# Half of a 31-tap depthwise convolution split over ScalarE and GpSimd, in a two-block model kernel

## The edit

The convolution of channel tile 1 leaves VectorE. ScalarE makes the product of each shifted row with its tap's weight (`tap_products`), in steps 3 to 10 of its own program, into one of four buffers; GpSimd adds them up, 30 adds in a chain. VectorE keeps the 31 taps of tile 0, now one behind the other, and the short convolution's four taps follow each other without long taps between. The numbers of taps in each step change. The means of pool tile 0 move from step 10 to behind step 13, and GpSimd's window sums of pool tile 1 get buffers of their own, so that they no longer wait for those means.

```diff
@@ -270,7 +266,8 @@
         cg = place(4, T2)
         plp = place(2, POOL_PAD + T2)
 
-        pool_sums = (pls[:, 0, :], pls[:, 1, :])
+        pool_sums = ((pls[:, 0, :], pls[:, 1, :]), (cu[:, 1, 0:POOL_PAD + T2], cxp))
+        products = (bvt, bgt, cg[:, 2, :], cg[:, 3, :])
@@ -448,6 +445,13 @@
             pool.dma_start(pwt, t["convb_pw_w_2"].rearrange("(k p) (m n) -> p k m n", p=P, n=P)
                            ).then_inc(S["pw_in"], 16)
 
+            for k in range(1, DW_K):
+                pool.wait_ge(S["prod_ready"], k + 1)
+                if k > 1:
+                    pool.wait_ge(S["prod_used"], k - 1)
+                nc.gpsimd.tensor_tensor(dwo[:, 1, :], dwo[:, 1, :], products[k % 4][:, 0:SEQ], ALU.add
+                                        ).then_inc(S["prod_used"], 1)
+            pool.wait_ge(S["prod_used"], DW_K - 1)
 
             steps = Steps(pool, S["pool_own"])
             steps.base = Lin(GROUPS)
@@ -456,9 +460,7 @@
             pool.wait_ge(S["xc_ready"], 4)
             for j in range(2):
                 pool.wait_ge(S["acc_read"], M_IN2 + 9 + j)
-                if j:
-                    pool.wait_ge(S["pool_ready"], 1)
-                (a, b), u = pool_sums, plp[:, j, :]
+                (a, b), u = pool_sums[j], plp[:, j, :]
                 steps.mark(add(a[:, 1:n], u[:, 1:n], u[:, 0:n - 1], ALU.add))
                 steps.mark(add(b[:, 3:n], a[:, 3:n], a[:, 1:n - 2], ALU.add))
@@ -833,7 +835,8 @@
                 if n == 12:
 
                     pe.wait_ge(S["rga_ready"], 4)
-                    pe.wait_ge(S["dw_ready"], 2)
+                    pe.wait_ge(S["dw_ready"], 1)
+                    pe.wait_ge(S["prod_used"], DW_K - 1)
                     for i, (c0, cn) in enumerate(TOKENS1):
                         for j in range(2):
@@ -1232,6 +1235,19 @@
                     m2 = rtmp[:, 4 * (j % 2) + 3, :]
                     ac(m2, m2, ACT.Sqrt).then_inc(S["mu_ready"], 1)
 
+            def tap_products(k0, k1):
+
+                for k in range(k0, k1):
+                    src = cu[:, 1, DW_K - 1 - k + META:DW_K - 1 - k + T2]
+                    w = par[:, C_DWW + 2 * DW_K - 1 - k:C_DWW + 2 * DW_K - k]
+                    if k == 0:
+                        ac(dwo[:, 1, :], src, ACT.Identity, scale=w, bias=par[:, C_DWB + 1:C_DWB + 2]
+                           ).then_inc(S["prod_ready"], 1)
+                        continue
+                    if k > 4:
+                        act.wait_ge(S["prod_used"], k - 4)
+                    ac(products[k % 4][:, 0:SEQ], src, ACT.Copy, scale=w).then_inc(S["prod_ready"], 1)
+
             def gelus(j0):
                 act.wait_ge(S["acc_read"], M_IN2 + 12 + j0)
                 for j in (j0, j0 + 1):
@@ -1244,6 +1260,8 @@
                     ac(b_hi[:, 4 + j, 0:SEQ], xc[:, j, META:T2], ACT.Copy).then_inc(S["yh_ready"], 1)
 
 
+            PRODUCTS = {3: (0, 5), 4: (5, 9), 5: (9, 13), 6: (13, 17), 7: (17, 20), 8: (20, 24), 9: (24, 28),
+                        10: (28, 31)}
             for n in range(14):
                 if n:
                     hi(Lin(U_IN2 + n + 2))
@@ -1254,6 +1272,10 @@
                     gate_roots((0, 1))
                 if n in GATE_STEPS:
                     gate_sigmoids(GATE_STEPS.index(n))
+                if n in PRODUCTS:
+                    if n == 3:
+                        act.wait_ge(S["cu_ready"], 1)
+                    tap_products(*PRODUCTS[n])
                 if n == 7:
                     gate_exps((0, 1))
@@ -1766,42 +1788,32 @@
             dve.wait_ge(S["rr_ready"], 3)
 
 
-            taps = ([(0, k) for k in range(8)] + [(1, k) for k in range(4)]
-                    + [(j, k + 8 - 4 * j) for k in range(23) for j in range(2)] + [(1, k) for k in range(27, DW_K)])
-            assert sorted(taps) == [(j, k) for j in range(2) for k in range(DW_K)], taps
-            last = [0, 0]
-
-            def long_tap():
-
-                j, k = taps.pop(0)
-                src = cu[:, j, DW_K - 1 - k + META:DW_K - 1 - k + T2]
-                at = C_DWW + DW_K * j + DW_K - 1 - k
-                w = par[:, at:at + 1]
-                if k == 0:
-                    ins = ts(dwo[:, j, :], src, w, par[:, C_DWB + j:C_DWB + j + 1], ALU.mult, ALU.add)
-                else:
-                    own.upto(last[j])
-                    ins = stt(dwo[:, j, :], src, w, dwo[:, j, :], ALU.mult, ALU.add)
-                if k == DW_K - 1:
-                    ins.then_inc(S["dw_ready"], 1)
-                else:
-                    own(ins)
-                    last[j] = own.n
+            taps = list(range(DW_K))
+
+            def long_conv(n):
+
+                for k in taps[:n]:
+                    src = cu[:, 0, DW_K - 1 - k + META:DW_K - 1 - k + T2]
+                    w = par[:, C_DWW + DW_K - 1 - k:C_DWW + DW_K - k]
+                    if k == 0:
+                        own.mark(ts(dwo[:, 0, :], src, w, par[:, C_DWB:C_DWB + 1], ALU.mult, ALU.add))
+                        continue
+                    ins = stt(dwo[:, 0, :], src, w, dwo[:, 0, :], ALU.mult, ALU.add)
+                    if k == DW_K - 1:
+                        ins.then_inc(S["dw_ready"], 1)
+                    else:
+                        own.mark(ins)
+                del taps[:n]
 
             def short_conv(j):
 
                 dve.wait_ge(S["acc_read"], M_IN2 + 5 + j)
                 c = xc[:, j, :]
                 w = [par[:, C_RGW + 4 * j + k:C_RGW + 4 * j + k + 1] for k in range(4)]
-                own(ts(c, cxp[:, 3:3 + T2], w[3], par[:, C_RGB + j:C_RGB + j + 1], ALU.mult, ALU.add))
-                for k in (2, 1, 0):
-                    n = own.n
-                    long_tap()
-                    own.upto(n)
-                    ins = stt(c, cxp[:, k:k + T2], w[k], c, ALU.mult, ALU.add)
-                    if k:
-                        own(ins)
-                ins.then_inc(S["xc_ready"], 1)
+                own.mark(ts(c, cxp[:, 3:3 + T2], w[3], par[:, C_RGB + j:C_RGB + j + 1], ALU.mult, ALU.add))
+                own.mark(stt(c, cxp[:, 2:2 + T2], w[2], c, ALU.mult, ALU.add))
+                own.mark(stt(c, cxp[:, 1:1 + T2], w[1], c, ALU.mult, ALU.add))
+                stt(c, cxp[:, 0:T2], w[0], c, ALU.mult, ALU.add).then_inc(S["xc_ready"], 1)
 
             def one_minus_a2(j):
@@ -1828,7 +1840,7 @@
             def means(j):
 
                 dve.wait_ge(S["psum_ready"], j + 1)
-                for rows, v in zip((slice(0, 64), slice(64, 128)), pool_sums):
+                for rows, v in zip((slice(0, 64), slice(64, 128)), pool_sums[j]):
                     own(tt(plp[rows, j, POOL_PAD:POOL_PAD + 16], v[rows, POOL_PAD:POOL_PAD + 16],
                            plp[rows, j, POOL_PAD:POOL_PAD + 16], ALU.subtract))
@@ -1860,7 +1872,7 @@
                 ins.then_inc(S["ln_ready"], 1)
 
 
-            TAPS = {1: 3, 2: 5, 3: 4, 4: 1, 5: 1, 6: 1, 7: 1, 8: 8, 9: 10, 10: 10, 11: 6}
+            TAPS = {1: 3, 2: 5, 3: 3, 4: 2, 5: 2, 6: 1, 7: 1, 8: 3, 9: 5, 10: 5, 11: 1}
             for n in range(14):
                 dve.wait_ge(S["unit_done"], U_IN2 + n + 1)
@@ -1874,6 +1886,8 @@
                     dst = plp[:, n - 8, POOL_PAD:POOL_PAD + T2]
                 else:
                     dst = cg[:, n - 10, :]
+                if n == 12:
+                    dve.wait_ge(S["prod_used"], DW_K - 1)
                 tt(halves(dst), acc2(Lin(M_IN2 + n)), halves(rr), ALU.mult).then_inc(S["acc_read"], 1)
                 if 0 < n < 13:
@@ -1882,19 +1896,16 @@
                     own.mark(tt(cu[:, 0, DW_K - 1:DW_K - 1 + T2], bvt, bgt, ALU.mult))
                 if n == 3:
                     dve.wait_ge(S["bg_ready"], 2)
-                    own.mark(tt(cu[:, 1, DW_K - 1:DW_K - 1 + T2], bvt, bgt, ALU.mult))
+                    tt(cu[:, 1, DW_K - 1:DW_K - 1 + T2], bvt, bgt, ALU.mult).then_inc(S["cu_ready"], 1)
                 if 4 <= n < 8:
                     short_conv(n - 4)
                 if n == 8:
                     one_minus_a2(0)
                     one_minus_a2(1)
-                for _ in range(TAPS.get(n, 0)):
-                    long_tap()
+                long_conv(TAPS.get(n, 0))
                 if n == 8:
                     scan(0)
                     scan(1)
-                if n == 10:
-                    means(0)
                 if n == 11:
                     one_minus_a2(2)
                     one_minus_a2(3)
@@ -1902,6 +1913,7 @@
                     layer_norm_sums()
                     scan(2)
                     layer_norm()
+            means(0)
             means(1)
             lo(Lin(U_OUT2 + 1))
             scan(3)
```

More of the change, by code:

```diff
@@ L134, in wait @@
         self.eng.wait_ge(self.sem, (self.base + self.n).v)
-    def upto(self, n):
-        self.eng.wait_ge(self.sem, (self.base + n).v)
     def mark(self, ins):
@@ L305, in build @@
             "meta_sq s2_ready r1_ready rr_ready "
```

(2 more changed lines are left out.)

## The program it belongs to

```python
CONV_K = 31

def _causal_depthwise_conv(x, w, b):
    K, C = w.shape
    y = lax.conv_general_dilated(
        x, w[:, None, :], window_strides=(1,), padding=[(K - 1, 0)],
        dimension_numbers=('NWC', 'WIO', 'NWC'), feature_group_count=C)
    return y + b

def _conformer_conv(v, gt, w_dw, b_dw, ln_g, ln_b, w_pw):
    u = v * jax.nn.sigmoid(gt)
    u = _causal_depthwise_conv(u, w_dw, b_dw)
    u = jax.nn.silu(_layernorm(u, ln_g, ln_b))
    return u @ w_pw

    # in second_block
    p = u @ w_in[l]
    p_pool, p_bval, p_bgate, p_cgate, p_cx = jnp.split(p, splits, axis=-1)
    y_a = _pool_mixer(p_pool, pool_w[l], pool_scale[l])
    y_b = _conformer_conv(p_bval, p_bgate, convb_dw_w[l], convb_dw_b[l],
                          convb_ln_g[l], convb_ln_b[l], convb_pw_w[l])
    y_c = _rglru_branch(p_cgate, p_cx, rg_conv_w[l], rg_conv_b[l], rg_w_a[l], rg_b_a[l],
                        rg_w_x[l], rg_b_x[l], rg_lambda[l])
    y = jnp.concatenate([y_a, y_b, y_c], axis=-1)
    h = h + y @ w_out[l]
```

## Baseline

| | value |
|---|---|
| median of three runs | 1344.5 us (1344.31 to 1345.11) |
| profiled execution | 1345.11 us, span 1343.2 us |
| VectorE busy over the span | 868.4 us (65%) |
| ScalarE, GpSimd busy over the span | 598.7 us (45%), 70.8 us (5%) |
| TensorE matmuls busy over the span | 1253.6 us (93%) |
| 830 to 862 us: TensorE, VectorE, ScalarE, GpSimd busy | 32.00, 31.42, 13.11, 0.00 us of 32 |
| 862 to 905 us: the same | 28.12, 42.58, 16.07, 12.02 us of 43 |
| 905 to 930 us: the same | 19.83, 22.87, 14.20, 5.35 us of 25 |
| granted clock in these three stretches | 1.00, 0.82, 0.83 |
| ScalarE, one pass of 128x528 (line 1233) | 644 ns |
| VectorE, means of the first pool tile | 893.6 to 895.3 us |

### Profiler output for the unedited kernel

The page is one execution under the profiler, slowest core; times in us unless marked ns, Lnnn a source line. Parts: engine busy times, 40 slices in busy tenths (PEclk is TensorE's granted clock), DMA queues, the critical chain, the costliest instruction groups (busy, mean ns, idle before and its releaser), DMA issues.

```text
span 1343.2 us, 17556 instructions
## 1 busy us (share of the span) xinstructions
PE 1253.6 (93%) x6213; PEld 1023.0 (76%) x6213; DVE 868.4 (65%) x1196; ACT 598.7 (45%) x909; POOL 70.8 (5%) x58
## 2 busy tenths in 40 slices
PE   7899999999988999999999699958999999999997
PEld 5687778777876887777777489956888888888885
DVE  4978888788873455666666667997655522455322
ACT  6456556655652344556556453444432211222112
POOL 0011110111011000000000000121000000000000
PEclk9999999999998999999999799979999999999999
DMA  5333233323323332222222032211333333333332
GB/s 154 109 97 110 79 94 96 107 78 94 98 74 86 94 94 79 69 74 66 74 62 63 26 97 82 64 47 48 94 94 94 94 94 94 94 94 94 110 94 78
DMA packets 203289, 115.57 MB, mean 86 GB/s; under 512 B 3456, under 2 KB 201216, under 8 KB 202224
## 3 DMA queue, kind: packets, MB, share of 16 engines
q1 hardware_dynamic: 201472, 104.50, 27.1%
q0 software_dynamic: 1776, 10.53, 2.3%
HBM read 112.85 MB, written 2.16 MB: 86 GB/s over the span
## 4 chain that ended last, share of the span: by engine, by line
PE 64%; DVE 23%; issue 6%; ACT 6%; DMA 1%; DVEq 0%; SPq 0%; ACTq 0%; POOL 0%
PE psum L508 59%; DVE w_lo L1344 4%; ACT w_hi L919 2%; DVE arena L1784 2%; DVE arena L1417 2%; DVE arena L1635 2%; DVE arena L1418 1%; DVE arena L1482 1%; PE psum L693 1%; DVE mixw L1506 1%; DVE mixw L1510 1%; DMA w_raw<-a_w_in 1%; ACT L1116 1%; ACT arena L1116 1%; DVE arena L1419 1%
## 5 line engine op out<-in xcount | busy, mean ns | idle before, releaser
L919 ACT ACTIVATE w_hi<-w_raw 128x1024 fp32r<-128x1024 f32 x191 | 202.2, 1059 | 520.8 <-PE psum L508 519.0
L508 PE MATMUL psum<-a_hi,w_hi 128*128 128x512 f32 (+1 forms) x1000 | 361.5, 380 | 5.8 <-DVE w_lo L1344 5.8
L508 PE MATMUL psum<-a_lo,w_hi 128*128 128x512 f32 (+1 forms) x1000 | 355.6, 374 | 0.0
L508 PE MATMUL psum<-a_hi,w_lo 128*128 128x512 f32 (+1 forms) x1000 | 353.8, 372 | 0.0
L1344 DVE TENSOR_TENSOR w_lo<-w_raw,w_hi 128x1024 fp32r<-128x1024 f32 x191 | 256.3, 1342 | 150.6 <-ACT w_hi L919 150.3
L508 PE MATMUL psum<-b_hi,w_hi 128*128 128x512 f32 x640 | 256.6, 401 | 8.0 <-DVE b_lo L1523 4.1
L508 PE MATMUL psum<-b_lo,w_hi 128*128 128x512 f32 x640 | 255.5, 399 | 0.0
L508 PE MATMUL psum<-b_hi,w_lo 128*128 128x512 f32 x640 | 254.0, 397 | 0.0
L508 PEld LDWEIGHTS psum<-a_hi,w_hi 128*128 128x128 f32 x1000 | 183.8, 191 | 43.5 <-issue 7.2
L508 PEld LDWEIGHTS psum<-a_hi,w_lo 128*128 128x128 f32 x1000 | 182.9, 191 | 33.9
L508 PEld LDWEIGHTS psum<-a_lo,w_hi 128*128 128x128 f32 x1000 | 182.9, 191 | 32.1
(11 more groups left out here) (264 smaller groups left out, 1259.7 us busy)
## 6 DMA issues: line engine op xcount, KB each, us to landing
w_raw<-a_w_in SPq DMA_DIRECT2D x49, 512.0 KB, 3.9
w_raw<-w_up SPq DMA_DIRECT2D x32, 512.0 KB, 3.9
w_raw<-w_down SPq DMA_DIRECT2D x32, 512.0 KB, 3.7
arena<-acs POOLq DMA_DIRECT2D x8, 1024.0 KB, 5.0
w_raw<-a_w_out SPq DMA_DIRECT2D x16, 512.0 KB, 3.7
w_raw<-w_kv SPq DMA_DIRECT2D x16, 512.0 KB, 3.9
w_raw<-b_w_in SPq DMA_DIRECT2D x16, 512.0 KB, 3.9
w_raw<-w_in SPq DMA_DIRECT2D x14, 512.0 KB, 3.8
```

The lines of the kernel that those rows point to most:

```text
L508: ins = mm(out, wv[:, u.par, k, :], xv[:, k0 + k, c0:c0 + cn], start=(first and begin and i == 0 and n == 0), stop=(last and end and i == ...
L919: ac(w_hi[:, u.par, :, :], w_raw[:, u.par, :, :], ACT.Copy).then_inc(S["hi_ready"], 1)
```

## On the chip

New time over old: 1.0053, so slower.

| | before | changed |
|---|---|---|
| median | 1344.8 us | 1353.14 us (1351.45 to 1354.27) |
| ratio | | 1.0053, 95% interval 1.004 to 1.0066 |
| profiled execution, span | 1345.11 us, 1343.2 us | 1353.51 us, 1351.7 us |
| VectorE, ScalarE, GpSimd busy | 868.4, 598.7, 70.8 us | 875.0, 618.9, 118.4 us |

The kernel became slower by about 8 us. VectorE runs 31 instructions fewer (1165 instead of 1196) and is busy 6.6 us longer.

A forecast was written before the change was run, and what follows sets the result against it. The prediction took VectorE to bound the stage between about 830 and 905 us. Taps saved, serial order and adds summed as -20.5 + 3.5 + 24 = +7 us, so 1351.5 us, with a range of 1341 to 1361 us.

The forecast's parts named there:

- VectorE bounds the stage: Between about 830 and 905 us VectorE is 98 to 99% busy; a microsecond saved there is one off the end.
- Taps saved: 31 of VectorE's 62 long taps leave, at 0.67 us each: about 20.5 us less.
- the serial order: On VectorE some 20 remaining taps and 12 short ones each wait for the one before, 0.11 us more: 3.5 us.
- The price of the adds: 30 GpSimd adds of 128x512, nearly all beside a busy VectorE, hold it up 0.8 us each: about 24 us.
- dearer case: Each GpSimd add blocks VectorE for 1.1 us, making the sum +16 us.
- When the adds end: GpSimd's adds take about 50 us from 831 us on and end near 885 us, ahead of need.
- The means move their 1.7 us: Means of the first pool tile go behind the last tile; 1.7 us leave one place and return in another.
- ScalarE has room for the products: ScalarE gets 31 products of about 0.65 us and has idle time for them.

## Afterwards

### Why the prediction was right, and which of its terms were off

The forecast was slower by 7 us, 1351.5 us; the kernel takes 1353.14 us, 8.3 us more than the kernel before (ratio 1.0053, interval 1.004 to 1.0066).

**The cause.** 30 adds on GpSimd hold VectorE up while VectorE bounds the stage. With the adds cut from 512 to 8 columns and the rest of the change left in place, the kernel took 1333.01 us, 20.1 us less. With 30 such adds put into the kernel before, for nobody's use, it took 1370.93 us, 26.4 us more. So the rest of the change gains 11.5 us, and the adds take 20.1 us back.

**VectorE bounds the stage: right for the changed kernel, with an edge that the forecast missed.** In the kernel before, VectorE was busy 42.58 of 43 us from 862 us on while TensorE waited 11.3 us for the last tap. But the forecast took a microsecond saved on VectorE as one off the end, all the way and from 830 us on, where TensorE was busy 32.00 of 32 us too. With the adds cut to 8 columns VectorE's busy time over the whole span is 18.4 us below that of the kernel before (850.0 against 868.4 us), and the time falls only 11.5 us. VectorE's idle time in the steps of the projection, from the start of the first eviction to the start of the last, grows from 4.6 to 12.2 us: it waits for TensorE, which is still busy without a gap from 830 to 862 us, and longer for the high parts of the weights, which ScalarE makes behind its new products and the gates. That is the step in which the forecast failed, and it bit again in an expectation: adds at half width were to give 1341 to 1347 us and gave 1336.29 us, since part of what they took from VectorE came out of these waits.

**Taps saved less the serial order, 20.5 - 3.5 = 17 us: about right on the engine.** Measured as busy time it is 18.4 us with the adds cut to 8 columns. Busy time leaves out the pauses between operations that wait for each other: the kernel before, put into serial order as a whole, took 5.9 us more, while VectorE's busy time grew by 4.4 us (872.8 against 868.4 us). The serial price of 3.5 us was charged to some 20 taps and 12 short operations as if they ran alone; but beside a GpSimd add, alternating and serial order both start an operation every 1.7 us, so there it costs hardly anything.

**The price of the adds, 24 us at 0.8 us each: right on the engine, in part by luck, and 4 us too high at the end.** The 0.8 us came from six taps that ran beside GpSimd's window sums in the kernel before: 7.12 us, taken as 2.8 us too long for three and a half large sums. At the step of the ten free taps (6.71 us) six take 4.1 us, so 3.0 us were lost, and beside them ran two and a half large sums, the end of one that began at 896.65 us and these, the last line being two small ones:

```profile
898.68 1.41 POOL L465 TENSOR_TENSOR arena<-arena 128x537 f32<-128x537 f32 x1
900.16 1.63 POOL L466 TENSOR_TENSOR arena<-arena 128x529 f32<-128x529 f32 x1
901.87 1.34 POOL L469 TENSOR_TENSOR arena<-arena,con 64x16 f32<-64x16 f32 x2
```

Read so, a large sum that meets a busy VectorE costs about 1 us or more, near the 1.1 us that the forecast gave as its dearer case. What brought the mean back to 0.8 us is that not every add meets such an operation. VectorE is busy 25.0 us longer with full adds than with adds of 8 columns (875.0 against 850.0 us), 0.83 us for each of the 30. One operation that meets an add pays more than that, 1.68 us instead of 0.77 us, but a few adds fall beside evictions from PSUM, which aren't held, or beside nothing. In the time of the kernel the 25.0 us appear as 20.1 us, as some of them fall into waits that VectorE would have had. This 4 us and the 5.5 us by which the gain was put too high nearly cancel, so that the total came out closer than its terms: -11.5 + 20.1 = 8.6 us, against -17 + 24 = 7 us.

**When the adds end: put too early.** They were to end near 885 us, ahead of need. The last seven ended at 900.2 us: GpSimd had to wait 11.93 and 4.47 us for products, because ScalarE's products stand behind its waits for VectorE's gate work. So GpSimd's window sums ran until 912.5 us instead of 903.2 us and still held VectorE up at 908.8 us (two operations of line 1821 in 3.32 us, 1.32 us for two when free). In the kernel before the window sums held VectorE up as well, a pair of this kind at 863.26 us (3.11 us) and the six taps above, so no run shows that the delay itself cost anything. The transposes did not wait for the adds: they began at 908.97 us, after VectorE's own last tap.

**The means move their 1.7 us: right.** From the eviction of the last projection tile to the output projection it is 12.15 us before (915.33 to 927.48 us) and 13.88 us after (921.50 to 935.38 us).

**ScalarE has room for the products: right for the changed kernel.** Its 30 scaled copies take 704 to 730 ns beside full adds (the forecast had 0.65 us) and 703 to 725 ns beside adds of 8 columns, so GpSimd doesn't lengthen them, and VectorE waits only 0.6 us for the weights' high part from 832 to 905 us. With the adds cut to 8 columns that wait is 5.1 us (1.0 us of it stands in the kernel before as well, at 906.6 us and so outside this stretch), and ScalarE becomes a limit of its own.

What holds VectorE up is told by the rows as an alternation. A step of the pair lasts 1.7 us, against 0.67 us for a tap in alternating order alone, so by estimate an add of 512 columns keeps VectorE out for about 1.05 us; beside adds of 256 columns a step lasts 1.17 us, which makes about half of that. The Trainium skill, in SBUF — State Buffer, section "Who interferes with whom", says the same as a rule: VectorE and GpSimd share a pair of ports, whoever issues first has it for its whole instruction, and the other fully blocks; it names VectorE instructions with two inputs in SBUF, and `tensor_scalar` in some modes. The traces agree: the two-input taps go from 0.77 to 1.68 us, the `tensor_scalar` of the short convolution from 0.55 to 1.52 us, and the eviction with one input in PSUM stays at 0.70 us. In which mode the `tensor_scalar` ran is not shown. The same section says that ScalarE waits for no one; the 0.70 to 0.73 us of its products agree.

Left open: how much of the 11.5 us that the change gains without its adds belongs to the new number of taps in each step and how much to the taps taken away; no run parted them.

### What to carry to other kernels

Before work goes from a busy VectorE to GpSimd, look in the trace for a place where both already run, and read VectorE's durations there: if they grow by about the length of the GpSimd instruction, a moved operation on data in SBUF gives VectorE back less than it saves or nothing. Here a tap removed was worth 0.67 us, and the add that replaced it cost 0.83 us. Price a saving only down to the next limit: 18.4 us less on VectorE were 11.5 us off the kernel, because TensorE and ScalarE's weight work then set the pace in part of the stage.

### What the runs showed of the hardware that I had not expected

- The hold scales with the width of the GpSimd instruction: VectorE's operation takes 0.77, 1.13 and 1.68 us beside adds of 8, 256 and 512 columns.
- The wait for the operation before (0.67 us against 0.78 us a tap) all but vanishes beside the adds: serial and alternating order both run at about 1.7 us a step. An experiment on instruction order made without the other engine's load would charge it wrongly.
- VectorE's scan (`tensor_tensor_scan`, both inputs in SBUF) is held too: 2.23 us at 881.80 us in the changed kernel, beside an add, and 1.26 us at 885.40 us without one.
